# The last normalisation of an encoder block: four output tiles of each half move from VectorE to GpSimd

**Profiler page.** One profiled execution on the slowest core, in us unless ns is written; L12 is line 12 of the kernel. 1 busy time (PEld: TensorE's weight loads), 2 busy tenths in 40 slices (PEclk: granted clock), 3 DMA queues, 4 the chain that ended last, 5 costly groups with the idle time before them and its releaser, 6 DMA issues.

```text
span 2645.5 us, 37943 instructions
## 1 busy us (share of the span) xinstructions
PE 2630.8 (99%) x14980; PEld 2307.9 (87%) x14980; DVE 2019.1 (76%) x2314; ACT 1284.6 (49%) x1609; POOL 178.6 (7%) x140
## 2 busy tenths in 40 slices
PE   9999999999999999999999999999999999999998
PEld 7989888888888888898888888888899898999887
DVE  8887777655565433488998999999899898898745
ACT  7545455434455233455545555554555353454543
POOL 0000000010000111100000000000000000000052
PEclk9999999999999999999999999999999999999999
DMA  7545423233333554446546555545666664653332
GB/s 252 154 143 169 123 87 96 80 91 119 98 100 103 183 210 124 145 127 177 166 144 178 168 158 173 175 138 166 175 198 213 211 211 140 207 140 106 94 101 99
DMA packets 135791, 392.75 MB, mean 148 GB/s; under 512 B 11600, under 2 KB 41424, under 8 KB 133072
## 3 DMA queue, kind: packets, MB, share of 16 engines
q1 hardware_dynamic: 119904, 342.27, 38.8%
q0 software_dynamic: 11232, 39.85, 8.5%
q10 hardware_dynamic: 4496, 8.44, 0.8%
HBM read 304.26 MB, written 46.40 MB: 133 GB/s over the span
## 4 chain that ended last, share of the span: by engine, by line
PE 97%; DVE 2%; ACT 1%; issue 0%; DMA 0%; DVEq 0%; ACTq 0%
PE ps L1218 23%; PE ps L848 23%; PE ps L1224 16%; PE ps L853 11%; PE ps L1220 4%; PE ps L1221 4%; PE ps L997 3%; PE ps L1003 3%; PE ps L837 1%; PE ps L835 1%; PE ps L836 1%; PE ps L918 1%; PE ps L1000 1%; PE ps L999 1%; PE ps L1250 1%; PE ps L907 0%
## 5 line engine op out<-in xcount | busy, mean ns | idle before, releaser
L1311 ACT ACTIVATE w_hi<-raw 128x1024 fp32r<-128x1024 f32 (+1 forms) x538 | 562.6, 1046 | 753.5 <-PE ps L1224 409.9
L848 PE MATMUL ps<-arena,w_hi 128*128 128x512 f32 x2704 | 647.6, 391 | 0.2 <-DVE res L2038 0.2
L848 PEld LDWEIGHTS ps<-arena,w_hi 128*128 128x128 f32 x2704 | 505.3, 188 | 108.7 <-issue 3.4
L1218 PE MATMUL ps<-arena,w_hi 128*128 128x512 f32 x1792 | 448.7, 392 | 0.0
L2586 DVE TENSOR_TENSOR w_lo<-raw,w_hi 128x1024 fp32r<-128x1024 f32 (+1 forms) x314 | 373.8, 1191 | 78.8 <-ACT w_hi L1311 77.3
L2026 DVE TENSOR_TENSOR w_lo<-raw,w_hi 128x1024 fp32r<-128x1024 f32 x172 | 219.1, 1275 | 224.5 <-ACT w_hi L1311 223.6
L1218 PEld LDWEIGHTS ps<-arena,w_hi 128*128 128x128 f32 x1792 | 322.3, 189 | 57.6
L1224 PEld LDWEIGHTS ps<-arena,w_lo 128*128 128x128 f32 x2468 | 332.3, 191 | 17.5
L1224 PE MATMUL ps<-arena,w_lo 128*128 128x256 f32 x2468 | 346.4, 283 | 0.0
L853 PE MATMUL ps<-arena,w_lo 128*128 128x512 f32 x1352 | 334.3, 389 | 0.0
L1311 ACT ACTIVATE hi<-raw 128x1024 fp32r<-128x1024 f32 (+1 forms) x182 | 189.6, 1042 | 243.4 <-PE ps L1224 212.8
(11 more groups left out here) (280 smaller groups left out, 3360.0 us busy)
## 6 DMA issues: line engine op xcount, KB each, us to landing
raw<-w_gu SPq DMA_DIRECT2D x174, 512.0 KB, 4.1
raw<-raw POOLq DMA_DIRECT2D x70, 512.0 KB, 7.7
raw<-w_in SPq DMA_DIRECT2D x68, 512.0 KB, 3.6
raw<-w_dn SPq DMA_DIRECT2D x64, 512.0 KB, 5.3
hid<-res SPq DMA_DIRECT2D x22, 1024.0 KB, 5.0
raw<-w_z SPq DMA_DIRECT2D x40, 512.0 KB, 5.4
raw<-w_o SPq DMA_DIRECT2D x32, 512.0 KB, 3.7
raw<-w_pg SPq DMA_DIRECT2D x32, 512.0 KB, 3.6
```

Source lines behind the costliest of these rows:

```text
L848: mm(ps[:, bank + t, :], w_hi[:, s, t, k], x[:, part, :], start=first and k == 0 and part == 0, stop=False)
L1218: mm(parts, w, x[:, :, k], start=fresh and k == 0, stop=False, skip_group_check=not fresh)
L1311: return nc.scalar.activation(out, in_, ACT.Copy, scale=scale)
```

**Timings so far.**

| what | us |
|---|---|
| median of 3 runs | 2646.94 (2646.85 to 2647.05) |
| span of the profiled execution, first to last instruction | 2645.5 |
| median less span | 1.44 |
| TensorE busy | 2630.8 |
| VectorE busy | 2019.1 |
| ScalarE busy | 1284.6 |
| GpSimd busy | 178.6 |

**Computes.**

```python
e = rmsnorm(p[i] @ w_ple_proj[i], g_ple_post[i])
gate = jax.nn.sigmoid(rmsnorm(h, g_ple[i]) @ w_ple_gate[i])
h = h + gate * e
...
return rmsnorm(h, g_final)     # y = h * rsqrt(mean(h * h) + 1e-6) * g
```

**Patch.** GpSimd multiplies tiles 12 to 15 of each half by the root, once the two last tiles have been scaled (`gained`) and the root is done (`rstd_done`); VectorE does the other twelve, in three and in four pieces. SP stores GpSimd's piece behind the second of the first half's pieces and ahead of the last of the second half's; there are nine stores as before. On ScalarE the logarithm and the exponential of a half go ahead of the scaling of its tiles 14 and 15. TensorE's first wait counts on `set_done`, and the semaphore `warm_set` is gone.

```diff
--- before.py
+++ after.py
@@ -296,8 +296,8 @@
                                                        sem("tail_res"))
         pg_sig, pg_mul, pg_res, gained = sem("pg_sig"), sem("pg_mul"), sem("pg_res"), sem("gained")
         fin_dve, tail_sq, out_done = sem("fin_dve"), sem("tail_sq"), sem("out_done")
+        fin_pool = sem("fin_pool")
         set_done = sem("set_done")
-        warm_set = sem("warm_set")
         kr_parts = sem("kr_parts")
         x_scaled, zt_made, zx_hi, zx_lo = sem("x_scaled"), sem("zt_made"), sem("zx_hi"), sem("zx_lo")
         z_hi, z_lo, z_used, z_sum = sem("z_hi"), sem("z_lo"), sem("z_used"), sem("z_sum")
@@ -351,7 +351,8 @@
         TAIL_SUM = [2 * ff_pair(G_PLE + 9), 2 * ff_pair(G_PLE + 10)]
         HALF = [slice(0, 256), slice(256, 512)]
         LAST_OUT = res[:, 0:8, :].rearrange("p r (h c) -> p (r h) c", h=2)
-        OUT_TILES = [((0, 4), (4, 9), (9, 12), (12, 16)), ((0, 2), (2, 4), (4, 7), (7, 11), (11, 16))]
+        OUT_TILES = [((0, 4), (4, 9), (9, 12)), ((0, 2), (2, 4), (4, 8), (8, 12))]
+        POOL_TILES = slice(12, 16)
 
         def as_piece(slot):
             return slot.rearrange("p k c -> p (k c)").rearrange("p (t k c) -> p t k c", t=2, k=KP)
@@ -819,10 +820,20 @@
                 for j in range(4):
                     load(g * 4 + N_PLE + j, j, w_pg, 4 * j, col)
             o_v = outT.rearrange("p (h k s) -> p h k s", h=2, k=KD)
+
+            def pool_store(th):
+                sp.wait_ge(fin_pool, th + 1)
+                of = LAST_OUT[:, POOL_TILES] if th else emb[:, POOL_TILES, HALF[th]]
+                sp.dma_start(o_v[:, th, POOL_TILES], of).then_inc(out_done, 16)
+
             for th in range(2):
                 for i, (a, b) in enumerate(OUT_TILES[th]):
-                    sp.wait_ge(fin_dve, 4 * th + i + 1)
+                    if th and i == 3:
+                        pool_store(th)
+                    sp.wait_ge(fin_dve, 3 * th + i + 1)
                     sp.dma_start(o_v[:, th, a:b], LAST_OUT[:, a:b] if th else emb[:, a:b, HALF[th]]).then_inc(out_done, 16)
+                    if th == 0 and i == 1:
+                        pool_store(th)
             sp.wait_ge(out_done, 16 * 9)
 
 
@@ -940,7 +951,7 @@
                         step()
 
 
-            pe.wait_ge(warm_set, 1)
+            pe.wait_ge(set_done, 1)
             for _ in range(16):
                 mm(ps[:, 7, :], r3[:, 0, 0, 0:P], r3[:, 0, 0, :], start=True, stop=True)
             in_group(0)
@@ -1479,7 +1490,7 @@
             whi(5, 1)
             for k in range(11, 16):
                 x_square(k)
-            act.wait_ge(set_done, 1)
+            act.wait_ge(set_done, 2)
             whi(6, 2)
             for k in range(4):
                 x_scale(k)
@@ -1990,10 +2001,10 @@
                 tail_sigmoid(th, 0)
                 tail_sigmoid(th, 1)
                 ln_exp_table()
+                root(6 + th, TAIL_SUM[th], 0, D, HALF[th])
                 act.wait_ge(tail_res, 2 * th + 2)
                 for k in (14, 15):
                     copy(emb[:, k, HALF[th]], res[:, k, HALF[th]], gn[:, G_FIN + k:G_FIN + k + 1]).then_inc(gained, 1)
-                root(6 + th, TAIL_SUM[th], 0, D, HALF[th])
                 if th == 0:
                     nc.scalar.preload_act_table(ACT.Sigmoid)
 
@@ -2137,7 +2148,7 @@
                 dve.wait_ge(o_hi, n + 1)
                 tt(out[:, :, 1, :], ps[:, 6:7, :], out[:, :, 0, :], ALU.subtract).then_inc(o_lo, 1)
 
-            nc.vector.memset(r3[:, 0, 0, :].bitcast(F32), 0.0).then_inc(warm_set, 1)
+            nc.vector.memset(r3[:, 0, 0, :].bitcast(F32), 0.0).then_inc(set_done, 1)
             nc.vector.memset(eps[:], EPS).then_inc(set_done, 1)
             dve.wait_ge(gains_in, 16)
 
@@ -3004,7 +3015,7 @@
 
             def finish(th, i):
                 a, b = OUT_TILES[th][i]
-                dve.wait_ge(gained, 14 if b <= 14 else 16 + 2 * th)
+                dve.wait_ge(gained, 14)
                 e = emb[:, a:b, HALF[th]]
                 out = LAST_OUT[:, a:b] if th else e
                 tt(out, e, rstd[:, 0:1, HALF[th]].broadcast_to([P, b - a, 256]), ALU.mult).then_inc(fin_dve, 1)
@@ -3020,9 +3031,8 @@
             tail_empty(1, 1)
             tail_add(1, 1)
             finish(0, 2)
-            finish(0, 3)
             recip(7, 6, TAIL_SUM[1], 0, D, HALF[1])
-            for i in range(5):
+            for i in range(4):
                 finish(1, i)
 
 
@@ -3083,6 +3093,12 @@
                 nc.gpsimd.tensor_tensor(r, r, tmp[:, 0:2, :], ALU.add).then_inc(pg_res, 1)
                 for s in (72 + 2 * g, 73 + 2 * g):
                     add_square(s, 72, 6, sq_b)
+            for th in range(2):
+                e = emb[:, POOL_TILES, HALF[th]]
+                pool.wait_ge(gained, 16 + 2 * th)
+                pool.wait_ge(rstd_done, 7 + th)
+                nc.gpsimd.tensor_tensor(LAST_OUT[:, POOL_TILES] if th else e, e,
+                                        rstd[:, 0:1, HALF[th]].broadcast_to([P, 4, 256]), ALU.mult).then_inc(fin_pool, 1)
 
 
 INPUTS = ["xT", "pT", "gains", "tables", "mats", "w_in", "w_z", "w_qb", "w_kvb", "w_a", "w_b", "w_o", "w_gu", "w_dn",
```

**Forecast.** TensorE sets the 2645.5 us span; the tail is VectorE's queue, then a store. Stalls, clock and store queue, less VectorE's savings, put the span at 2649.5; plus 1.44 gives 2651.0, range 2649.0 to 2652.7.

**Effect.** Change in run time: +0.14%.

The changed kernel takes 2650.91 us (median of 21 runs, 2650.23 to 2651.55) against 2646.94 for the kernel before in 21 runs (2646.61 to 2648.04): 3.97 us more, ratio 1.0014, 95% interval 1.0008 to 1.0021. The forecast was 2651.0, slower by less than 0.2%.

A forecast was written before the change was run, and what follows sets the result against it.

The forecast's parts named there:

- Semaphore at the start: At kernel start, TensorE's first wait still counts the same first memset and ScalarE's wait comes late enough: zero.
- ScalarE's order: In both halves' tails, putting the logarithm and exponential ahead of two scalings gains nothing; counted as 0.
- First stall: First half: VectorE's `finish(0,1)` waits for GpSimd's whole multiplication, moving the last square's end by +2.21 us.
- Clock: TensorE's last column-sum matmul, starting later, costs zero or 0.70 us more if the clock has fallen; middle taken, +0.35.
- Root ahead of `finish(0,3)`: Second root's chain on VectorE no longer waits behind that instruction; its multiplication starts 0.04 after the exponential: -0.69 us.
- Second half: VectorE's four `finish` instructions take 3.53 us for twelve tiles plus one 2.21 wait for GpSimd.
- Stores: At the end, three 512 KB stores go nearly together and queue for bandwidth; last lands at 2649.17, span ends 0.36 later.
- no turn-taking: Rival: a broadcast operand spares VectorE the stall beside GpSimd in both halves; 2646.2 us, chance 0.08.
- VectorE's queue keeps its turn: Rival: GpSimd gets in only after VectorE's `finish` instructions, `finish(0,1)` in the first half; 2650.0 us, chance 0.08.
- GpSimd slower on broken rows: Rival: GpSimd's multiplications take 3.0 us each, 0.6 more in each stall; 2652.2 us, chance 0.16.
- The 115 ns: Skill's delay of a blocked GpSimd job after VectorE's end; would lengthen each stall some 0.25 us; prediction used the rows.

The follow-up runs named there:

- root_first: Kernel before, with only ScalarE's logarithm and exponential moved ahead of the two scalings; 2647.11 us against 2647.12 for the kernel before.
- root_psum: Changed kernel, but VectorE also writes each half's root into PSUM and its finish instructions read that copy; 2646.86 us against 2646.84 for the kernel before.
- store_order: Changed kernel with GpSimd's second store one place earlier in SP's queue, ahead of tiles 4 to 8; 2650.66 us against 2647.12 for the kernel before.
- copy_root: Changed kernel, but ScalarE copies each half's root into PSUM for VectorE's later pieces; 2646.62 us against 2647.12 for the kernel before.

**Why the prediction was right.**

Its terms against the changed kernel's trace, counted from the first half's root:

- **Semaphore at the start, ScalarE's order:** 0 each. The second is shown by root_first. The first was not tried alone, and its zero stays argued; the first half's root comes at 2625.83 to 2626.97 in the profiles with the changed semaphore (root_psum, which adds a write ahead of it, left out) and at 2626.53 and 2627.02 in the two without.
- **First stall:** +2.21 forecast; `finish(0,1)` took 3.69 for 1.48, +2.21. It had no cover, as said: the last square ends 9.19 after the first root instead of 7.07, +2.12. Most of the missing 0.09 is `tail_empty(1,1)`, which started 0.40 after the first tile's square did before and starts 0.34 after it now.
- **Clock:** +0.35 as the middle of 0 to 0.70; it was +0.52. The clock fell sooner than in the profile before (2634.28 against 2635.76; 8.45 after the first root against 9.23), so the matmul ran wholly at the lower level. The prediction took the moment of the fall over from the old profile, but it isn't fixed: in store_order, with the same TensorE list, it came 9.13 after the first root. Its price for a fallen clock, 0.70, was 0.18 too high, since the two matmuls took 1.22 and not twice 0.70; that the middle of its two cases came within 0.17 is luck.
- **Root ahead of `finish(0,3)`:** -0.69 forecast, -0.62 measured: line 2059 starts 0.11 after the exponential's end (2637.26), not 0.04, as line 2056 ends together with the exponential. The first half of the kernel before shows the same 0.11 (`2625.19 0.43 DVE L2048 TENSOR_TENSOR acc<-acc,rstd 128x256 f32<-128x256 f32 x1`, behind the exponential's end at 2625.08); the prediction didn't read it there.
- **Second half:** 3.53 + 2.21 = 5.74 forecast, 5.71 measured.
- **Stores:** from VectorE's end to the span's end 2649.53 - 2645.04 = 4.49 forecast, 2649.0 - 2644.46 = 4.54 measured, 3.38 before. That they queue is shown by store_order, whose size was missed by 0.2.

Sum: +2.12 + 0.52 - 0.62 + (5.71 - 4.70) + (4.54 - 3.38) = +4.19, against +4.20 in the tail. The forecast's terms give 2.21 + 0.35 - 0.69 + 1.04 + 1.11 = +4.02; the errors, -0.09, +0.17, +0.07, -0.03 and +0.05, partly cancel. Of the rivals, "no turn-taking" is out by the durations and by root_psum; "VectorE's queue keeps its turn" by `finish(0,1)`, which began before GpSimd ended and waited for it; "GpSimd slower on broken rows" by 2.42 and 2.36 us in root_psum, where nothing holds GpSimd up. The 115 ns that the prediction weighed didn't show: GpSimd ended 2.26 and 2.20 behind VectorE's end, sooner than the 2.40 that it takes alone. The Trainium skill (SBUF — State Buffer, section "A bandwidth-pool intuition that's wrong") has that figure from a transfer whose descriptors GpSimd writes, and not from a multiplication on GpSimd.

**What to carry to other kernels.**

In these runs, a multiplication of two SBUF tiles handed to an idle GpSimd was free for VectorE where VectorE's multiplications beside it read one SBUF tile and one from PSUM; where they read two SBUF tiles, each GpSimd instruction cost VectorE 2.2 of the 2.4 us that it takes alone, and that goes on the path wherever VectorE's list is the path. Other operations were not tried in the experiments. Where a shared factor is the second operand, a copy of it in PSUM, made by an engine that is idle, takes the stall away. And before counting on a shorter list at the end of a kernel, see how long the last stores need once they start: here copy_root, in which GpSimd costs VectorE nothing, won 0.64 us of the tail, which the medians can't resolve.

**What the runs showed of the hardware that was not expected.**

An operand that is broadcast and rows of 256 that lie apart cost GpSimd nothing over the plain 2.40 (2.42 and 2.36 in root_psum). Two VectorE writes of the same product into PSUM and SBUF follow each other in 0.34 us (2625.33 and 2625.67 in root_psum), where the steps ahead of them, each behind a wait for the one before, start 0.46 apart.
